# Two pairs of experts per block: down products behind one run of 128-column work, and a first gather for one pair at a time

### What is the reference?

```python
p_top, g_sel = lax.top_k(p_group, 1)              # 1 of 4 groups
e_val, e_sel = lax.top_k(fine, TOP_E)             # 2 of its 8 experts
gate = (p_top * jax.nn.softmax(e_val, axis=-1)).reshape(-1)
...
def expert_block(args):
    xb, e = args
    return (jax.nn.silu(xb @ w_gate[e]) * (xb @ w_up[e])) @ w_down[e]
...
y_rows = y_rows * row_gate[:, None].astype(y_rows.dtype)
out = jnp.zeros((n_tok + 1, d), y_rows.dtype).at[row_token].add(y_rows)[:n_tok]
```

### What was edited?

In each quad TensorE now does gate and up of the first pair, gate and up of the second, then one run of 128-column work for both pairs (scatter of both pairs of the quad before, eight transposes of `aa`, four of the gates, the whole gather of the next quad), then the four halves of the two down products. The units are loaded in that order. The gather of the first quad comes in two halves of 128 columns (`gather_pair`), the second of which stands between the two `hidden`. `aa`, `aTe`, `ye` and `pgT` exist twice, one for each pair. The scatter of zeros in the first quad and the two memsets that made them are gone; in the last quad the first pair is scattered between the two down products, the second at the end.

```diff
+        def unit_of(j):
+            w = j % 12
+            kind, half = (2, (w - 8) // 2) if w >= 8 else (w // 2 % 2, w // 4)
+            pair = 2 * (j // 12) + half
+            return kind, pair, 2 * pair + j % 2
...
+                def gather_pair(j):
+
+                    for h, b in enumerate((T, X)):
+                        for d in range(4 * h, 4 * h + 4):
+                            for t in range(TT):
+                                last = pe.matmul(b[:, (d % 4) * P:(d % 4) * P + P], xn[:, t, d * P:d * P + P], pick[:, t, P * j:P * j + P],
+                                                 start=(t == 0), stop=(t == TT - 1))
+                        last.then_inc(m["gathered"], 1)
+
+                def scatter(pairs, ends=None):
+
+                    for t in range(TT):
+                        for j in pairs:
+                            for hf in range(2):
+                                if ends is not None and t == 0:
+                                    pe.wait_ge(m["y_drained"], ends + hf)
+                                last = pe.matmul(B(2 * t + hf), pgT[i][j][:, t * P:t * P + P], ye[i][j][:, 512 * hf:512 * hf + 512],
+                                                 start=False, stop=True, skip_group_check=True)
...
+                def quad(q, it, qd):
+
+                    more, pr = qd < QUADS - 1, 2 * it
+                    hidden(q, it, qd, 0)
+                    if qd == 0:
+                        gather_pair(1)
+                    hidden(q, it, qd, 1)
+                    if qd > 0:
+                        pe.wait_ge(m["pg_drained"], it + 1)
+                        pe.wait_ge(m["y_drained"], 2 * pr + 2)
+                        scatter((0, 1))
+                    hidden_turned(pr, 0)
+                    hidden_turned(pr, 1)
+                    pe.wait_ge(m["pickg_ready"], it + 1)
+                    gates_turned(it)
+                    if more:
+                        pe.wait_ge(m["p_ready"], it + 2 + i)
+                        gather(0, U)
                         pe.wait_ge(m["at_drained"], pr + 1)
...
+                        gather(1, T)
+                        pe.wait_ge(m["at_drained"], pr + 2)
+                        gather(2, X)
+                        pe.wait_ge(m["pg_drained"], it + 2)
+                        gather(3, G)
                     for j in range(2):
...
+                        unit = 12 * qd + 8 + 2 * j
+                        pe.wait_ge(m["at_drained"], pr + j + 1)
+                        units_landed(unit, q)
+                        for hf in range(2):
+                            if j == 0 and hf == 1:
+                                pe.wait_ge(m["pg_drained"], it + 2)
+                            if more and j == 0:
+                                pe.wait_ge(m["xt_drained"], 4 * it + (5, 8)[hf])
+                            down(j, unit, hf)
+                        if not more and j == 0:
+                            pe.wait_ge(m["y_drained"], 2 * pr + 4)
+                            scatter((0,))
...
-                    for piece, b in enumerate((G, U, X, T)):
-                        gather(piece, b)
+                    gather_pair(0)
                     for qd in range(QUADS):
                         quad(q, it0 + qd, qd)
...
                 def quad(it, qd, base, more):
...
-                    bias_of(4 * qd, 0, 6)
-                    gated(2 * it)
-                    bias_of(4 * qd, 6, 12)
-                    upped(2 * it)
-                    bias_of(4 * qd + 1, 0, 12)
+                    bias_of(4 * qd, 0, 5)
+                    gated(2 * it, 0)
+                    bias_of(4 * qd, 5, 12)
+                    upped(2 * it, 0)
+                    bias_of(4 * qd + 1, 0, 9)
+                    gated(2 * it + 1, 1)
+                    bias_of(4 * qd + 1, 9, 12)
+                    bias_of(4 * qd + 2, 0, 5)
+                    upped(2 * it + 1, 1)
                     if more:
                         dve.wait_ge(m["gathered"], 4 * it + 4)
                         picks(mo.do, pick, 4 * qd + 4, False)
```

More of the change, by code:

```diff
@@ L1131, in gather @@
                     last.then_inc(m["gathered"], 1)
[L1133 to L1140, removed]
+                def gather_pair(j):
[13 more added lines that the diff above has]
+                                                 start=False, stop=True, skip_group_check=True)
+                                if ends is not None and j == 1:
+                                    last.then_inc(m["last_scatter"], 1)
                 def product(b, x, j, k, kk, c0):
@@ L1164, in hidden, with gates_turned @@
                         last.then_inc(m[name], 1)
[L1166 to L1168 removed]
+                def gates_turned(it):
+                    for j in range(2):
+                        for t in range(TT):
+                            last = pe.transpose(G[:, (2 * j + t) * P:(2 * j + t) * P + P], pickg[:, t, P * j:P * j + P], ident[:, :])
@@ L1175, in hidden_turned, with down @@
                     last.then_inc(m["at_filled"], 1)
[L1177 to L1180, removed]
+                def down(j, unit, hf):
                     for k in range(4):
-                        last = product((G, U)[hf], aTe, unit + 4, k, 4, 512 * hf)
+                        last = product(((U, G), (T, X))[j][hf], aTe[j], unit, k, 4, 512 * hf)
@@ L1628, in down, with gates_turned @@
-                def down(pr, hf):
-                    act.wait_ge(m["y_filled"], 2 * pr + hf + 3)
-                    act.activation(ye[:, 512 * hf:512 * hf + 512], (G, U)[hf], ACT.Copy).then_inc(m["y_drained"], 1)
-                def quad(it, more):
-                    for j in range(2):
-                        pr = 2 * it + j
-                        gate(pr)
-                        hidden_turned(pr)
-                        gates_turned(pr)
-                        down(pr, 0)
-                        if more and j == 1:
-                            for piece, b in enumerate((X, T, X, T)):
-                                gathered(it + 1, piece, b)
-                        down(pr, 1)
+                def gates_turned(it):
+                    act.wait_ge(m["pg_filled"], it + 2)
+                    for j in range(2):
+                        ins = act.activation(pgT[i][j], G[:, 2 * P * j:2 * P * j + 2 * P], ACT.Copy)
+                    ins.then_inc(m["pg_drained"], 1)
@@ new lines, in quad @@
+                def quad(it, more, first=False):
+                    pr = 2 * it
+                    gate(pr)
+                    if first:
+                        gathered_pair(it, 1)
+                    gate(pr + 1)
+                    hidden_turned(pr, 0)
+                    hidden_turned(pr, 1)
+                    gates_turned(it)
+                    if more:
+                        for piece, b in enumerate((U, T, X, G)):
+                            gathered(it + 1, piece, b)
+                    for j in range(2):
+                        for hf in range(2):
+                            down(pr, j, hf)
@@ L1644, in moe @@
                 with act.Fori(0, n) as q:
-                    for piece, b in enumerate((G, U, X, T)):
-                        gathered((q + before) * QUADS, piece, b)
-                    with act.Fori(0, QUADS - 1) as qd:
+                    gathered_pair((q + before) * QUADS, 0)
+                    quad((q + before) * QUADS, True, True)
+                    with act.Fori(1, QUADS - 1) as qd:
                         quad((q + before) * QUADS + qd, True)
```

104 lines of the change are left out of this document (48 added, 56 removed).

### What does the profiler show before the change?

How to read it: one execution, slowest core, us unless ns; L and a number is a source line. 1 busy time by engine, 2 the same in 40 slices (tenths; PEclk the granted TensorE clock), 3 DMA queues, 4 the chain that set the end, 5 groups by cost and what they waited for, 6 DMA issues and landing times.

```text
span 2057.2 us, 21454 instructions
## 1 busy us (share of the span) xinstructions
PE 1996.5 (97%) x8126; PEld 1097.3 (53%) x8126; DVE 897.8 (44%) x1829; ACT 372.1 (18%) x767; POOL 91.4 (4%) x171
## 2 busy tenths in 40 slices
PE   8999999999999999799999999989998999999997
PEld 5556666545766658554443444447765434444442
DVE  3354552345355327856776666661534110111102
ACT  2321000033100010121111111112333111111111
POOL 1021110001111000000000000000001000000000
PEclk9999999999999999999999999999999999999999
DMA  7427885333588751629999999993244999999995
GB/s 266 143 103 270 313 297 206 137 123 123 194 316 299 264 179 67 248 77 418 428 427 427 428 428 427 428 375 119 92 164 164 386 412 427 427 427 427 426 427 224
DMA packets 110993, 593.09 MB, mean 288 GB/s; under 512 B 16823, under 2 KB 21430, under 8 KB 85046
## 3 DMA queue, kind: packets, MB, share of 16 engines
q1 hardware_dynamic: 97846, 541.48, 65.7%
q0 software_dynamic: 13056, 50.33, 6.4%
HBM read 590.74 MB, written 1.05 MB: 288 GB/s over the span
## 4 chain that ended last, share of the span: by engine, by line
PE 89%; DMA 4%; DVE 4%; POOL 1%; issue 1%; ACT 1%; SPq 0%; POOLq 0%; DVEq 0%; ACTq 0%
PE bank L1146 30%; PE bank L802 11%; PE bank L815 11%; PE bank L1029 7%; PE bank L738 6%; PE bank L1130 6%; PE bank L1137 5%; DMA ring<-in_moe_w_up 3%; PE bank L941 3%; PE bank L1049 3%; PE bank L850 1%; PE bank L1263 1%; DMA seventh<-in_moe_w_up 1%; POOL rstd L663 1%; PE bank L1281 1%
## 5 line engine op out<-in xcount | busy, mean ns | idle before, releaser
L1146 PE MATMUL bank<-ring,work 128*64 128x512 f32 x2336 | 636.2, 594 | 5.5 <-DMA ring<-in_moe_w_up 4.4
L1146 PEld LDWEIGHTS bank<-ring,work 128*64 128x64 f32 x2336 | 202.2, 137 | 323.4 <-issue 323.0
L2438 DVE SCALAR_TENSOR_TENSOR work<-work 128x512 f32<-128x512 f32 x384 | 258.6, 745 | 5.1 <-DVE work L2435 4.9
L802 PE MATMUL bank<-hT,ring 128*128 128x256 f32 x1024 | 223.4, 379 | 0.7 <-ACT hT L1421 0.7
L815 PE MATMUL bank<-ring,work 128*128 128x512 f32 x512 | 222.5, 593 | 0.0
L802 PEld LDWEIGHTS bank<-hT,ring 128*128 128x128 f32 x1024 | 194.7, 190 | 32.4 <-issue 6.9
L2442 DVE SCALAR_TENSOR_TENSOR work<-work,bank 128x512 f32<-128x512 f32 x32 | 21.9, 685 | 393.2 <-ACT work L1618 393.2
L2167 DVE SCALAR_TENSOR_TENSOR work<-ring,seventh,work 128x512 f32<-128x512 f32 x168 | 126.3, 752 | 136.5 <-DMA ring<-in_ada_w 131.3
L1146 PE MATMUL bank<-seventh,work 128*64 128x512 f32 x400 | 176.6, 594 | 0.0
L815 PEld LDWEIGHTS bank<-ring,work 128*128 128x128 f32 x512 | 97.3, 190 | 115.4 <-issue 114.7
L1029 PE MATMUL bank<-hT,ring 128*128 128x256 f32 x608 | 137.3, 388 | 0.4 <-ACT hT L1535 0.4
(11 more groups left out here) (391 smaller groups left out, 1664.2 us busy)
## 6 DMA issues: line engine op xcount, KB each, us to landing
ring<-in_moe_w_gate SPq DMA_DIRECT2D x54, 2048.0 KB, 17.3
ring<-in_moe_w_down SPq DMA_DIRECT2D x47, 2048.0 KB, 20.3
ring<-in_moe_w_up SPq DMA_DIRECT2D x45, 2048.0 KB, 20.1
ring<-in_ada_w POOLq DMA_DIRECT2D x48, 1024.0 KB, 9.1
ring<-in_w_up SPq DMA_DIRECT2D x16, 2048.0 KB, 12.9
ring<-in_w_down SPq DMA_DIRECT2D x16, 2048.0 KB, 10.3
ring<-in_w_in SPq DMA_DIRECT2D x10, 2048.0 KB, 8.2
seventh<-in_moe_w_gate SPq DMA_DIRECT2D x10, 2048.0 KB, 20.8
```

Source lines behind the costliest of these rows:

```text
L802: last = pe.matmul(B(4 + b)[:, (c % 2) * S:(c % 2) * S + S], w[:, k, c * P:c * P + P], hT[:, k, :], start=(k == 0), stop=(k == DT - 1))
L1146: last = pe.matmul(b[h, :], x[:, k, h], rows_of(i, j + e, k)[:, c0:c0 + 512], start=(k == 0), stop=(k == kk - 1))
L2438: mo.do(dve.scalar_tensor_tensor(fl(bias[:, h]), mask_b, rbt[:, bass.ds(12 * bk + h, 1)], fl(bias[:, h]), ALU.mult, ALU.add))
```

### How long did it take before?

| | us |
|---|---|
| median of 3 runs | 2060.52 (2058.84 to 2065.08) |
| profiled execution | 2059.16 |
| its span | 2057.2 |
| first expert stage, first gather to end of last down product | 904.21 to 1371.34 |
| second expert stage, the same | 1580.73 to 2042.84 |

### What happened to the run time?

New time over old: 1.0033, so close to no change.

The changed kernel takes 2069.36 us (2064.91 to 2070.78, 5 runs) against 2060.52 (2058.84 to 2066.05, 5 runs), a ratio of 1.0033 with an interval of 1.0018 to 1.0048. That is 6.8 us slower by the ratio (8.8 by the medians), just over the 0.3% that the prediction called telling, and inside its range. The profiled execution took 2068.26 us, its span 2066.3 against 2057.2.

The account below looks back on a forecast made before the run. Transfers were taken as the slower limit (58.9 us a quad against TensorE's 57.4). Stage one +4.3, stage two -0.5, plus 1 us for rival 1 gave +4.8: 2065.3 on the median 2060.52, range 2060 to 2072.

Parts of the forecast that it names:

- the 0.3% that the prediction called telling: Whole kernel: 0.3% (6.2 us) is about what a measurement tells from no change.
- The first gather: Start of each stage: halving the gather starts the gate product and frees the first slot 3.3 and 3.7 us earlier.
- The first quad: First quad of each stage: transfers idle about 3.4 and 2.6 us for want of slots, 1.6 before; net +1.8 and +1.0.
- The landing of the last up: End of each stage: the last up unit is two units earlier in the load list, -9.8 us.
- rival 1: Stage one: transfers run dry in every quad, 31.3 against 31.2 us, a draw; +8 instead of +1, 2072; chance 0.24.
- The tail: End of stage one: 34.0 us of work behind the last awaited up unit, against 18.4; net +5.8 us after the earlier landing.
- The sum of the stages: Stage one +4.3, stage two -0.5, plus 1 us for the first rival's lower end: together +4.8 us.
- Rival 2: Clock falls at each wait for units, 1.5 to 2.9 us behind each of some ten: 2080 to 2094 us; chance 0.05.
- the signs that the prediction is wrong: In the new profile: no TensorE waits for up units, a tail not near 34 us, or the clock dropping at waits.
- Rival 3: Both stages: TensorE sets the end, faster, 2044 us; needs transfers at 443 GB/s; chance 0.07 with any other gain over 6.2.
- the 0.06 above +6.2: Whole kernel: the part of the forecast's 0.64 chance (+1 to +7 us) that lies above +6.2 us.

Follow-up runs that it names:

- the second profile: The changed kernel run once more, unaltered, against the kernel before: 2066.44 us against 2060.88, ratio 1.0034.
- the experiment with the whole gather: Changed kernel with each stage's first gather undone, all four experts' 256 columns at once, new quad order kept: 2071.71 us, ratio 1.0051 to the kernel before.
- The half-loaded units: Half of each down unit's rows not loaded from the second quad on: changed kernel 2048.84 us (ratio 0.9943), kernel before 2056.47 (0.9977).
- last_quad_by_pairs: Changed kernel with only the last quad of each stage in the old pair-by-pair order: 2066.59 us, ratio 1.0035 to the kernel before.

### Why was the prediction right, and where it was not?

- **The first gather.** In stage one the first weights were issued 916.97 - 904.55 = 12.4 us behind the gather's start, against 15.7: -3.3, as predicted. In stage two 1601.89 - 1589.31 = 12.6 against 17.1: -4.5 where -3.7 was said, since the half gather took 5.46 us and not 6.3. That was the luck of one execution: in the second profile it took 6.50, and the gain was 3.5.
- **The first quad.** The spell came where it was put. It is 2.5 us by the windows of 950 to 970 ((76.5 + 32.5) x 10 / 427.5) and 2.2 by the experiment with the whole gather, not 3.4; before it was 1.6. A net loss of 0.6 to 0.9 instead of 1.8. That it gives back the early gather is shown from both sides: without the early gather it is gone, and where it was taken out with the gather left early, stage one became 2.9 us shorter from the first issue on (though one more edit was in that).
- **The landing of the last up.** 425.3 us behind the first issue in stage one (predicted 432.8 + 1.8 - 9.8 = 424.8, and +1 for rival 1), 2016.10 - 1601.89 = 414.2 in stage two, as predicted. In stage one the smaller loss of the first quad is made up for by dips further on.
- **The tail.** 34.0 us in stage one, as predicted. In stage two 2051.91 - 2016.10 = 35.8: the last up product ran partly at half clock, 8.78 us instead of 7.09. There it is paid, because no wait for a transfer follows.
- **The sum of the stages.** Predicted +4.8, measured 4.6 + 0.5 = +5.1. The terms of the sum held in sign and place. That it fits to 0.3 us is in part luck: stage one was put at +5.3 with rival 1's share and came out at +4.6, stage two at -0.5 and came out at +0.5, by 1.8 us in the tail less 0.8 at the first gather. By the second profile the sum is +5.4. Where the loss of stage one lies the three parts show, from the gather to the first issue, from there to the landing of the last up, and behind it: 15.7 + 432.8 + 18.6 = 467.1 us before, 12.4 + 425.3 + 34.0 = 471.7 after.
- **Rival 1, the draw.** It came out as a draw. The rate is 427 to 428 behind the clean waits and dips to 405 and 407 behind the two slow up products, some 1 us each: 1.7 us of lateness is enough to lose. The sum on record puts the restart at 1.5 us where the text around it has 1.3; with 1.3 it is 31.1 against 31.2, a draw as well. The half-loaded units fit the same mechanism: waits in stage one with 7 slots, none with 9.
- **Rival 2, the clock.** I gave 0.05 to a fall at each wait. It fell at three of nine waits, behind 2.0 to 2.7 us; 2.5 us in the earlier trace rows had left it at 1.00. A clock that drops at the waits was one of the signs that the prediction is wrong, so that sign came in part, but at a small price: I put 1.5 to 2.9 us on each, and a fall costs stage one 0.4 to 0.5 us while the next wait is for transfers. The Trainium skill, page "TensorE: Matmul & The Clock Gate", section "HAM oscillation — how this bites in real kernels", tells of such a fall at waits for DMA, at every turn and behind waits longer than any here; here the trace agrees for three of the waits and not for the other six. So the page's rule does not by itself give the time that the prediction put beside it.
- **Rival 3, TensorE sets the end.** It does not: the chain ends behind a transfer in both stages.
- **What the sum did not have** is the stretch between the stages, which it carried over unchanged and which was 3.6 us longer in the profiled execution. It is the clock of some hundred instructions, and such a long stretch was seen in either order: in one of six profiles of the new order and its variants, and in one of six of the old (the 213.0 us of last_quad_by_pairs are VectorE's). It is about as large as the gap between the forecast, 2065.3, and the median. By the stages the result lies in the middle of the forecast's +1 to +7, by the ratio at its upper end, in the 0.06 above +6.2, and by the medians in rival 1's +7 to +12, though the dips that rival 1 stands for are worth some 2 us only.
- **What stays open.** The ratio, 1.0033 and again 1.0034, is 7 us, and the stages hold 5.1 to 5.5 of them. In the second series the lowest times of the two kernels are 5.3 us apart (2058.56 and 2063.87), the highest 8.7 (2064.68 and 2073.38): the shortest executions differ by what the stages hold, and the rest is scatter, wider in the changed kernel. Whether the new order causes that, twelve profiles don't tell.

### What carries over to other kernels?

Where transfers bind and TensorE is 97% busy all the same, look for three moments: when the first slot comes free, where no slot comes free for longer than the loads in hand last, and what stands behind the last transfer. Work won ahead of the first slot is given back in large part at the next dry spell unless that is closed as well; closing it took one product ahead of one gather, with one drain taken out of the way, and took 2052.33 us against 2061.90, where regrouping everything made the kernel slower. A longer run of one kind of work lengthens the stretch in which nothing is freed, and puts more behind the last transfer. And an engine that had time to spare can set the end when the work of another moves: VectorE did so when the last quad was put back in pairs.

### What did the runs show of the hardware?

A wait of 2.0 to 2.7 us was sometimes followed by a product partly at half clock (8.78 us for 7.09, granted clock 0.91 over 20 us) and sometimes not, in either order. The instructions ahead of an expert stage run at a clock that differs from one execution to the next (3.76 or 2.03 us for the same 16 of 128 columns), in executions of the same program as well (208.8 and 213.0 us between the stages of the changed kernel); that step of about 4 us is over half of the change's effect.
